# The end of a decoder layer: both column halves of the down-projection in one PSUM bank, and the store from two queues

## The edit

The two column halves now lie on the two partition halves of one bank, and the two 128-row parts `j` are added up in the bank by accumulation. Behind it everything is on 128 partitions by 512 columns: token t with columns 0 to 511 is on partition t, and with columns 512 to 1023 on partition 64 + t. The residual and the final gain are loaded in that form, each by two DMAs. The sum of squares of a token then lies on two partitions; a matmul with `halves_sum`, a 128x128 matrix of ones at (p, p) and (p, p ± 64), adds them and gives the sum to both. It is done twice, into two banks, one read by ScalarE and one by VectorE. The gain moves from GpSimd to VectorE, the last scaling is split at column 320 between VectorE and ScalarE, and SyncE and ScalarE each store one column half.

```diff
+OUT_SPLIT = 320
...
+ORDER += [("SUM",)]
...
-        x2_own = place("x2_own", [OWN, D], F32, at_m)
-        out_sb = place("out_sb", [OWN, D], F32, at_m + D * 4)
+        x2_own = place("x2_own", [P, BW], F32, at_m)
+        out_sb = place("out_sb", [P, BW], F32, at_m + D * 4)
...
 SyncE:
-                    sp.dma_start(gF[:, :], g_final[0].partition_broadcast(OWN)).then_inc(gf_loaded, 16)
+                    for v in range(2):
+                        sp.dma_start(gF[v * OWN:(v + 1) * OWN, :],
+                                     g_final[0, v * BW:(v + 1) * BW].partition_broadcast(OWN)).then_inc(gf_loaded, 16)
...
-                    sp.dma_start(x2_own[:, :], x2[HALO:NQ, :]).then_inc(x2_moved, 16)
+                    for v in range(2):
+                        sp.dma_start(x2_own[v * OWN:(v + 1) * OWN, :],
+                                     x2[HALO:NQ, v * BW:(v + 1) * BW]).then_inc(x2_moved, 16)
             sp.wait_ge(out_ready, 2)
-            sp.dma_start(out, out_sb[:, :]).then_inc(out_stored, 16)
-            sp.wait_ge(out_stored, 16)
+            sp.dma_start(out[:, 0:BW], out_sb[0:OWN, :]).then_inc(out_stored, 16)
+            sp.wait_ge(out_stored, 32)
 GpSimd:
-            for n in range(2):
-                cols = slice(n * BW, (n + 1) * BW)
-                pool.wait_ge(x3_ready, n + 1)
-                pool.tensor_tensor(x3g[:, cols], x3[:, cols], gF[:, cols], ALU.mult).then_inc(x3g_ready, 1)
 ScalarE:
-                    for n in range(2):
-                        wait_full(act, ("DN", n))
-                        act.copy(lo_sb[:, n * BW:(n + 1) * BW], B(("DN", n))[OWN:2 * OWN, :]).then_inc(lo_half_ready, 1)
-                    for n in range(2):
-                        act.wait_ge(x3_ready, n + 1)
-                        act.activation(out_sb[:, n * BW:(n + 1) * BW], x3[:, n * BW:(n + 1) * BW], ACT.Square,
-                                       accum_out=nrm[0:OWN, 4, n:n + 1]).then_inc(x3_sq, 1)
-                    act.wait_ge(ssF_ready, 1)
-                    act.wait_ge(x3_sq, 2)
-                    act.activation(nrm[0:OWN, 5, 0:1], nrm[0:OWN, 4, 1:2], ACT.Sqrt, scale=1.0 / D,
-                                   bias=nrm[0:OWN, 4, 2:3]).then_inc(root_ready, 1)
-                    act.wait_ge(x3g_ready, 2)
-                    act.wait_ge(rstd3_ready, 1)
-                    act.activation(out_sb[:, BW:], x3g[:, BW:], ACT.Copy, scale=nrm[0:OWN, 5, 1:2]).then_inc(out_ready, 1)
+                    act.wait_ge(x3_ready, 1)
+                    act.activation(out_sb[:, :], x3[:, :], ACT.Square, accum_out=nrm[:, 4, 0:1]).then_inc(x3_sq, 1)
+                if name == "SUM":
+                    wait_full(act, item)
+                    act.activation(nrm[:, 5, 0:1], B(item)[:, 0:1], ACT.Sqrt, scale=1.0 / D, bias=eps[:, :]).then_inc(
+                        root_ready, 1)
+                    act.wait_ge(x3g_ready, 1)
+                    act.wait_ge(rstd3_ready, 1)
+                    act.activation(out_sb[:, OUT_SPLIT:], x3g[:, OUT_SPLIT:], ACT.Copy, scale=nrm[:, 5, 1:2]).then_inc(
+                        out_ready, 1)
+                    act.wait_ge(out_ready, 2)
+                    act.dma_start(out[:, BW:], out_sb[OWN:, :]).then_inc(out_stored, 16)
 VectorE:
+                if item == ("DN", 0):
+                    dve.tensor_tensor(halves_sum[:, :, :], ident[:, 0:OWN].unsqueeze(1).to_broadcast([P, 2, OWN]),
+                                      ident[:, OWN:].unsqueeze(1).to_broadcast([P, 2, OWN]), ALU.add).then_inc(both_ready, 1)
                 if item == ("DN", NU - 1):
-                    ... (per half: add the bank and x2_own, then add lo_sb; two small steps for the mean)
+                    dve.wait_ge(x2_moved, 32)
+                    wait_full(dve, ("DN",))
+                    dve.tensor_tensor(x3[:, :], B(("DN",)), x2_own[:, :], ALU.add).then_inc(x3_ready, 1)
+                    dve.wait_ge(gf_loaded, 32)
+                    dve.wait_ge(x3_ready, 1)
+                    dve.tensor_tensor(x3g[:, :], x3[:, :], gF[:, :], ALU.mult).then_inc(x3g_ready, 1)
+                if name == "SUM":
+                    root_f, y, t, v = (nrm[:, 5, i:i + 1] for i in range(4))
+                    wait_full(dve, ("SUM2",))
+                    link(dve.tensor_scalar(v, B(("SUM2",))[:, 0:1], -0.5 / D, -0.5 * EPS, ALU.mult, ALU.add))
                     dve.wait_ge(root_ready, 3)
                     link(dve.reciprocal(y, root_f))
                     link(dve.tensor_scalar(t, y, y, v, ALU.mult, ALU.mult))
                     dve.scalar_tensor_tensor(y, t, 1.5, y, ALU.add, ALU.mult).then_inc(rstd3_ready, 1)
                     dve.wait_ge(rstd3_ready, 1)
                     dve.wait_ge(x3g_ready, 1)
-                    dve.tensor_scalar(out_sb[:, 0:BW], x3g[:, 0:BW], y, None, ALU.mult).then_inc(out_ready, 1)
+                    dve.tensor_scalar(out_sb[:, 0:OUT_SPLIT], x3g[:, 0:OUT_SPLIT], y, None, ALU.mult).then_inc(out_ready, 1)
 TensorE:
-                    for n in range(2):
-                        for j in range(2):
-                            ins = pe.matmul(B(("DN", n))[OWN * j:OWN * j + OWN, :], glu[:, 2 * c + j, :],
-                                            wv[:, 2 * j + n, :], start=c == 0, stop=c == NU - 1)
+                    for j in range(2):
+                        for n in range(2):
+                            ins = pe.matmul(B(("DN",))[OWN * n:OWN * n + OWN, :], glu[:, 2 * c + j, :],
+                                            wv[:, 2 * j + n, :], start=c == 0 and j == 0, stop=c == NU - 1 and j == 1)
+                if name == "SUM":
+                    pe.wait_ge(both_ready, 1)
+                    pe.wait_ge(x3_sq, 1)
+                    for to in (item, ("SUM2",)):
+                        wait_bank(pe, to)
+                        pe.matmul(B(to)[:, 0:1], halves_sum[:, :, :].rearrange("p v t -> p (v t)"), nrm[:, 4, 0:1],
+                                  start=True, stop=True).then_inc(fullsem(to), 1)
```

More of the change, by code:

```diff
@@ L150, in end_tag @@
     name, u, _ = load
-    return {"DN": ("DN", 1)}.get(name, (name, 3) if name in KV else (name,) if name in ("QA", "QM", "O") else (name, u))
+    return {"DN": ("DN",)}.get(name, (name, 3) if name in KV else (name,) if name in ("QA", "QM", "O") else (name, u))
 def glu_late(item):
@@ L234, in plan_banks @@
             if item[1] == 0:
-                for n in range(2):
-                    use(("DN", n), 6 + n)
+                use(("DN",), 6)
+        elif name == "SUM":
+            use(item, 7)
+            use(("SUM2",), 3)
         elif done:
@@ L326, in build @@
         prob = place("prob", [NQ, 4, WIN], F32, at_p)
-        x2, gF = place("x2", [NQ, D], F32, at_p), place("gF", [OWN, D], F32, at_p + D * 4)
+        x2, gF = place("x2", [NQ, D], F32, at_p), place("gF", [P, BW], F32, at_p + D * 4)
         probT = small("probT", [P, 3, NT, NQ])
-        rstdF = small("rstdF", [P, WIN])
+        at_n = region(WIN * 4)
+        rstdF, halves_sum = place("rstdF", [P, WIN], F32, at_n), place("halves_sum", [P, 2, OWN], F32, at_n)
         at_c = region(BW * 4 + max(WIN * 4, 2 * TR))
@@ L358, in build @@
         assert at_s + 2 * TR + SLOT <= base[0]
-        lo_sb = place("lo_sb", [OWN, D], F32, at_r)
-        x3, x3g = place("x3", [OWN, D], F32, at_r + D * 4), lo_sb
+        x3, x3g = place("x3", [P, BW], F32, at_r + D * 4), place("x3g", [P, BW], F32, at_r)
         h_hi, h_lo = small("h_hi", [P, KT, NQ], F32R), small("h_lo", [P, KT, NQ], F32R)
@@ L451, in build @@
         glu_tap, glu_acc, glu_silu, act_ready = sem("glu_tap"), sem("glu_acc"), sem("glu_silu"), sem("act_ready")
[L452 to L455, removed]
+        x3_ready, x3_sq, both_ready, x3g_ready, rstd3_ready, out_stored = (
+            sem("x3_ready"), sem("x3_sq"), sem("both_ready"), sem("x3g_ready"), sem("rstd3_ready"), sem("out_stored"))
+        out_ready = sem("out_ready")
         dve_step, act_step, pool_step = sem("dve_step"), sem("act_step"), sem("pool_step")
@@ L601, in _ @@
                 ins.then_inc(lo_ready_pool, 1)
-            pool.wait_ge(gf_loaded, 16)
-            for n in range(2):
-                cols = slice(n * BW, (n + 1) * BW)
-                pool.wait_ge(x3_ready, n + 1)
-                pool.tensor_tensor(x3g[:, cols], x3[:, cols], gF[:, cols], ALU.mult).then_inc(x3g_ready, 1)
         @block.scalar
@@ L1542, in _ @@
                     if c == 0:
-                        wait_bank(pe, ("DN", 0))
-                        wait_bank(pe, ("DN", 1))
+                        wait_bank(pe, ("DN",))
                     load = LOAD_AT[("DN", 0, c)]
@@ L1548, in _ @@
                     wv = blocks(raw(load))
-                    for n in range(2):
-                        for j in range(2):
-                            ins = pe.matmul(B(("DN", n))[OWN * j:OWN * j + OWN, :], glu[:, 2 * c + j, :],
-                                            wv[:, 2 * j + n, :], start=c == 0, stop=c == NU - 1)
```

(10 more changed lines are left out.)

## What the kernel has to compute

```python
h2 = rms_norm(x, norm_ffn_g[layer])
u = causal_dwconv(h2 @ w_up[layer], conv_ffn[layer])
gate, up = jnp.split(u, 2, axis=-1)
x = x + (jax.nn.silu(gate) * up) @ w_down[layer]      # (tokens, 2816) @ (2816, 1024)
...
return rms_norm(x, norm_final_g)                      # x * rsqrt(mean(x*x) + EPS) * norm_final_g
```

## The kernel as it stood

| | |
|---|---|
| time, median of 3 runs | 296.53 us (296.26 to 297.01) |
| the profiled execution, its own time | 296.15 us |
| its span, slowest core (core 7) | 294.6 us |
| spans of the other cores | 284.7 to 289.6 us |
| TensorE matmul busy | 269.7 us (92%) |
| VectorE, ScalarE, GpSimd busy | 202.4, 183.2, 86.7 us |
| bytes by DMA | 72.29 MB, mean 245 GB/s |
| down-projection matmuls, records | 88, mean 596 ns |

### Its profile

The page is one execution under the profiler, slowest core; times in us unless marked ns, Lnnn a source line. Parts: engine busy times, 40 slices in busy tenths (PEclk is TensorE's granted clock), DMA queues, the critical chain, the costliest instruction groups (busy, mean ns, idle before and its releaser), DMA issues.

```text
span 294.6 us, 4501 instructions; the slowest of 8 cores (284.7 to 294.6 us)
## 1 busy us (share of the span) xinstructions
PE 269.7 (92%) x1323; PEld 179.0 (61%) x1323; DVE 202.4 (69%) x358; ACT 183.2 (62%) x265; POOL 86.7 (29%) x48
## 2 busy tenths in 40 slices
PE   5598959999999989999999999999999996999980
PEld 4485847687587878688555576655566663563320
DVE  0668475988876688257759899944999982775423
ACT  0742698726434678444788887429998878834313
POOL 1000037038305000982500006476000609900003
PEclk9999989999999999999999999999999997999997
DMA  6999970428930330298599999999999999999801
GB/s 81 291 336 296 364 291 6 145 106 321 291 139 7 136 142 3 109 291 315 185 279 311 344 335 333 230 394 317 329 345 297 388 318 328 351 338 341 336 9 36
DMA packets 11158, 72.29 MB, mean 245 GB/s; under 512 B 1269, under 2 KB 1525, under 8 KB 2943
## 3 DMA queue, kind: packets, MB, share of 16 engines
q1 hardware_dynamic: 10991, 71.86, 73.8%
q10 hardware_dynamic: 144, 0.15, 0.2%
HBM read 71.48 MB, written 0.26 MB: 244 GB/s over the span
## 4 chain that ended last, share of the span: by engine, by line
PE 50%; DMA 16%; DVE 14%; issue 9%; ACT 5%; SPq 4%; POOLq 1%; DVEq 1%; POOL 0%; ACTq 0%
DMA w_slot<-w 16%; PE ps L1323 8%; PE ps L1324 8%; PE ps L1328 8%; PE ps L1552 7%; PE ps L1298 4%; PE ps L1299 4%; PE ps L1300 4%; DVE w_lo L521 2%; DVE cacc L1047 2%; PE ps L1335 2%; SPq L542 2%; ACT ps L703 1%; PE ps L1509 1%; PE ps L1495 1%
## 5 line engine op out<-in xcount | busy, mean ns | idle before, releaser
L600 POOL TENSOR_TENSOR w_lo<-w_slot,w_hi 128x1024 fp32r<-128x1024 f32 x30 | 79.2, 2663 | 134.2 <-ACT w_hi L624 134.2
L624 ACT ACTIVATE w_hi<-w_slot 128x2048 fp32r<-128x2048 f32 x51 | 96.5, 1918 | 28.6 <-DMA w_slot<-w 17.3
L521 DVE TENSOR_TENSOR w_lo<-w_slot,w_hi 128x2048 fp32r<-128x2048 f32 x36 | 83.8, 2349 | 3.9 <-ACT w_hi L624 1.7
L1323 PE MATMUL ps<-w_hi,h_hi 128*66 128x512 f32 x136 | 54.8, 403 | 0.3 <-DVE w_lo L521 0.3
L1324 PE MATMUL ps<-w_lo,h_hi 128*66 128x512 f32 x136 | 54.5, 401 | 0.0
L1328 PE MATMUL ps<-w_hi,h_lo 128*66 128x512 f32 x136 | 37.2, 395 | 0.0
L1246 DVE SCALAR_TENSOR_TENSOR cv<-ps,par,cv 128x64 f32<-128x64 f32 x88 | 18.9, 277 | 14.1 <-ACT cv L817 12.8
L1298 PE MATMUL ps<-hT_hi,w_hi 128*128 128x512 f32 x64 | 26.3, 411 | 2.2 <-ACT vm L675 1.8
L1323 PEld LDWEIGHTS ps<-w_hi,h_hi 128*66 128x66 f32 x136 | 18.8, 139 | 13.5 <-issue 2.7
L1328 PEld LDWEIGHTS ps<-w_hi,h_lo 128*66 128x66 f32 x136 | 18.6, 138 | 12.8 <-issue 0.4
L1324 PEld LDWEIGHTS ps<-w_lo,h_hi 128*66 128x66 f32 x136 | 18.9, 139 | 11.6 <-issue 0.6
(11 more groups left out here) (259 smaller groups left out, 382.2 us busy)
## 6 DMA issues: line engine op xcount, KB each, us to landing
w_slot<-w SPq DMA_DIRECT2D x62, 1024.0 KB, 16.2
xt<-x_tok SPq DMA_DIRECT2D x1, 2048.0 KB, 19.4
x_win<-xT SPq DMA_DIRECT2D x4, 256.0 KB, 7.4
w_slot<-w SPq DMA_DIRECT2D x4, 256.0 KB, 8.3
x_win<-xT SPq DMA_DIRECT2D x1, 1024.0 KB, 9.9
x_own<-x_own SPq DMA_DIRECT2D x1, 264.0 KB
x<-x_own SPq DMA_DIRECT2D x1, 264.0 KB
gF<-g_final SPq DMA_DIRECT2D x1, 256.0 KB, 15.2
```

What stands on the lines that cost most here:

```text
L521: eng.tensor_tensor(lo(n), raw(n), hi(n).bitcast(F32), ALU.subtract).then_inc(done, 1)
L600: ins = pool.tensor_tensor(lo(n)[:, cols], raw(n)[:, cols], hi(n)[:, cols].bitcast(F32), ALU.subtract)
L624: act.activation(hi(n), raw(n), ACT.Copy).then_inc(hi_ready, 1)
L1323: pe.matmul(dst, hi(k), wh[:, k, :], start=first and k == 0, stop=False)
```

## A guess before measuring

TensorE was taken as the limit until the last down-projection matmul, then a serial tail ends the program. Tail savings of 0.71, 0.33 and perhaps 0.1 us, together about 1.1, gave 295.4 us, range 294.8 to 296.3.

## Measured

Run time went down by 1.1%.

| | before | after |
|---|---|---|
| time, median of 20 runs each | 295.63 us (292.46 to 318.04) | 293.28 us (289.91 to 303.43) |
| ratio | | 0.989, 95% interval 0.9861 to 0.9919 |
| the profiled execution: its time, its span | 296.15, 294.6 us | 291.78, 290.2 us |
| spans of the eight cores, mean | 288.9 us (284.7 to 294.6) | 287.5 us (285.3 to 290.2) |

The kernel is faster by 1.1% in this set. The ratio and its interval are of undisturbed runs: they leave out those in which one die took over 1% longer at a lower granted clock, and those over 1.5% above their kernel's fastest, here 8 of the changed kernel's 20 runs and 2 of the other's. With only the runs above 300 us left out (2 and 1), the means are 293.06 and 295.34 us, 2.3 us apart, a ratio of 0.992.

What follows compares the result with a forecast made beforehand.

Steps and rivals of the forecast that it cites:

- this very sum: Serial tail: 0.71 us less up to the scaling, 0.33 less in the scaling, perhaps 0.1 in the store; together about 1.1.
- The down-projection itself: Up to its last matmul TensorE is the limit; same matmuls, still paired on two partition halves, so no change expected.
- Folded pairs that stop overlapping: Down-projection rival: folded pairs no longer overlap, so the kernel loses; no size or own chance, slower overall 0.06.
- The fold of the adds: Tail, full bank to square: one add of 0.68 us and a hand-over of 0.11, with the second half's add gone.
- The matmul that joins the sums: Tail, between square and root: a new one-column matmul, estimated at 0.5 us with weight load and two hand-overs.
- The scaling: Tail, last scaling: from 512 columns in 0.73 us to 192 on ScalarE and 320 on VectorE, 0.4 us; 0.33 less.
- The store: End of the tail: 256 KB takes 2.9 us from issue to landing; cut in two queues, perhaps 0.1 us less.
- The rival of a store that lands later on the second queue: End of the tail: second queue's store lands later than one store did; 1.5 us longer gives 296.9; slower overall 0.06.
- two things had to go at once: Tail: GpSimd's two multiplications, lasting until 290.46 us, and the norm's chain end together; both go, so the gain isn't swallowed.

## Looking back

### Why the prediction was right about the tail and wrong about the time

**The main cause.** The gain is the shorter serial tail behind the last matmul. From the start of the last add out of the bank to the end of the span the eight cores took 8.35 us as a mean before and 7.27 after, 1.08 less. In a second set of runs on one chip, the mean span of the eight cores was 290.00 us for the kernel before and 288.77 for the changed one, 1.23 less (give or take 0.53). When two idle multiplications then made the changed kernel's tail 1.67 us longer, its mean span rose by 1.61 us (give or take 0.59), and the ratio of its time to the kernel before went from 0.9956 to 1.0002 (0.9959 to 1.0044). That tail was 0.59 us longer than the one before the change. The prediction had said about 1.1 us, from this very sum.

**The down-projection itself.** It was predicted not to change, as the matmuls stay in pairs on the two partition halves. That held: on the slowest core it is 19.6 us from the first to the last start of its 88 records, before and after, with a mean of 596 ns a record. Folded pairs that stop overlapping, which the prediction had named as a way to lose, did not come.

**The fold of the adds.** Predicted: one add of 0.68 and a hand-over of 0.11 up to the square. Measured 0.79, where this add, the two adds of the lower partial sums behind it and the hand-over to the second half's square had made it 2.00. VectorE and ScalarE take as long for 128 partitions as for 64: the add out of the bank is 0.69 against 0.68 us, the square 0.63 against 0.61. This one step gives 1.21 us, more than the whole gain.

**The matmul that joins the sums.** Estimated at 0.5 us on top of the 0.80 between square and root, so 1.30; measured 1.42. It was mis-sized by 0.12 us. The chain that ended last has 0.24 us of issue between the end of the square's sum and this matmul.

**The scaling and the small steps.** The scaling went from 0.73 to 0.45 us on ScalarE, predicted 0.4. From the root's start to the issue of the store it is 2.05 us instead of 2.37: 0.32 less, for the 0.33 of the sum.

**The store.** Predicted 0.1 less, measured 0.17 (3.18 to 3.01 us from issue to end). With both halves issued by SyncE it was 3.22, so this is the second queue's doing. The rival of a store that lands later on the second queue has this much in it: the part issued by ScalarE lands 2.7 us after its issue, the other 2.3, and both still end before one store of 256 KB, which took 2.9.

**GpSimd.** It was predicted that two things had to go at once, since GpSimd's multiplications and the norm's chain ended together. Both do go, but not by two causes: on 128 partitions GpSimd needs 1.27 us for what took it 2.80, so with the gain left on GpSimd the tail was 7.24 us all the same. The Trainium skill, page GPSIMD Engine Reference, section Architecture, gives it eight cores of 16 lanes, each for 16 partitions of its own, 128 lanes in all. The halving agrees with this, as operations on 64 partitions leave half of these lanes without work.

**Where the prediction was wrong.** It gave 295.4 us with a range of 294.8 to 296.3; the median was 293.28, a ratio of 0.989 (0.9861 to 0.9919). The step that failed is the last one: subtracting the tail's gain from a level of 296.53 us, the median of three runs, in a range of 1.5 us, as if nothing else could move the time. Of the 2.1 us between 295.4 and 293.28, 0.9 is this level: over 20 runs the kernel before had a median of 295.63, with undisturbed ones from 292.5. The other 1.2 us are what the first 20 runs gained beyond the predicted 1.1. The time is that of the slowest of eight cores, and in nine undisturbed runs of the unedited kernel before that core was 2.4 to 5.3 us above the mean of the eight. The profile had shown this in its spans (284.7 to 294.6 us), and the prediction did not use it. In the profiled pair the slowest core alone fell by 4.4 us, since before it one core had waited 2.5 us for ScalarE, which had itself waited for late weights in the up-projection, and had then run at 0.66 of the clock; the mean over the cores fell by 1.4. The same kind of wait (2.3 us) was seen on one core of the changed kernel with both stores issued by SyncE, so the change does not remove it.

**What stays open.** The tail's 1.08 us is 0.37% of 295.6, a ratio of 0.9963; that lies outside the interval of the first 20 runs (0.9861 to 0.9919) and inside that of the 12 of the second set (0.9917 to 0.9994). With only the runs above 300 us left out, the time fell by 2.3 us in the first set and by 1.9 in the second, give or take 1.0 and 0.9 (an estimate from the single times), so both sets lean to more than the tail, and the second is not clear of it. The mean span does not show this surplus: in the second set it fell by 1.23. The same changed kernel had a mean span of 288.08 us over those 18 runs of the first set and of 288.77 over the 10 of the second, so the first set was faster by 0.7 us with no edit at all. With the longer tail the changed kernel's mean span was 0.38 us above that of the kernel before (give or take 0.56), where the tail alone makes 0.59. So what the change brings ahead of the tail is 0.2 us, give or take 0.6, and not 2; with only the two loads split the ratio was 0.9999. I hold the rest of the first number for scatter of the slowest core; that is argued and not shown.

### What to carry to other kernels

Here VectorE and ScalarE took as long for an operation on 64 partitions as for one on 128 (0.68 and 0.69 us for the add): if two halves sit behind each other in columns, put them on the two partition halves of one PSUM bank, and pay one small matmul (0.62 us here) for what must be joined across them; the adds it saves were worth twice that (1.21 us). Sum such a tail from one core's timeline, where it repeats to a few hundredths of a microsecond. For the time of an eight-core program look at the spans of all cores as well: here a gain of 0.4% is smaller than what the slowest core moves from run to run, and neither three runs nor one pair of profiles tell it.

### What the runs showed of the hardware that was not expected

A matmul in the tail can meet a TensorE whose clock falls. In the changed kernel TensorE had been idle for 1.88 us when the two small matmuls came. On five of the eight cores, the slowest among them, they took 0.58 us, with a granted clock of 1.00. On the other three they took 0.65 to 0.74 us. On core 4 the clock fell while they ran, as these two windows show (us, busy us and instructions of PE, PEld, DVE, ACT, POOL, then granted clock, DMA share, GB/s), and VectorE's part of the tail began up to 0.16 us later than on the slowest core:

```profile
283.73 0.74 PE L1547 MATMUL ps<-nrm,halves_sum 128*128 128x1 f32 x4 [1.87 <-ACT out_sb L831]
...
283.50:284.00 0.50, 0.27 (x3) 0.30 (x3) 0.00 (x0) 0.00 (x0) 0.00 (x0) 1.00 0.00 0
284.00:284.50 0.50, 0.47 (x3) 0.39 (x2) 0.00 (x0) 0.26 (x1) 0.00 (x0) 0.50 0.00 0
```

With two multiplications more ahead of the tail's add, TensorE had been idle for 3.40 us. On core 0 the granted clock of the 2 us from 287 on was 0.50, the lower of its two levels (1.2 GHz), and the two matmuls took 0.98 us. On core 2 of the same execution, also idle for 3.40 us, the clock was still 1.00 and they took 0.58, so the same idle time can end at either level. The Trainium skill, page TensorE: Matmul & The Clock Gate, section Part 1: The HAM clock gate, describes a gate that drops the array to half rate by how busy it has been lately. The trace agrees on the two levels, with 1.00 and 0.50 in these windows. So a longer tail makes itself longer still: the added multiplications took 1.46 us, and the mean tail grew by 1.67.

Two stores of 128 KB issued 0.57 us apart on one queue end only 0.21 us later than two issued together on two queues (3.22 against 3.01 us from the first issue to the end of the span).
